# Sample attention: branch weights applied to the branch products instead of the exponentials

**Profile.** How to read it: one execution, slowest core, us unless ns; L and a number is a source line. 1 busy time by engine, 2 the same in 40 slices (tenths; PEclk the granted TensorE clock), 3 DMA queues, 4 the chain that set the end, 5 groups by cost and what they waited for, 6 DMA issues and landing times.

```text
span 1253.8 us, 25140 instructions
## 1 busy us (share of the span) xinstructions
PE 1215.7 (97%) x9256; PEld 1085.7 (87%) x9256; DVE 827.2 (66%) x1512; ACT 585.6 (47%) x1051; POOL 193.5 (15%) x379
## 2 busy tenths in 40 slices
PE   5999999999999999999989998999999999999997
PEld 3899999999999999997556667989999999988775
DVE  2787777776433375242588876688888888733466
ACT  3365555554211145253467554246565566532443
POOL 3000000000000037642391160041000000041000
PEclk9999999999999989999999999979999999999999
DMA  9935555555732255668251074523333323393563
GB/s 295 281 106 183 160 177 165 175 168 158 237 89 77 79 132 121 158 165 248 65 151 37 19 224 113 186 99 95 96 102 95 98 85 92 107 297 124 167 185 127
DMA packets 222258, 179.85 MB, mean 143 GB/s; under 512 B 48200, under 2 KB 199544, under 8 KB 222089
## 3 DMA queue, kind: packets, MB, share of 16 engines
q1 hardware_dynamic: 215265, 160.28, 43.5%
q0 software_dynamic: 6896, 18.35, 4.9%
HBM read 169.47 MB, written 13.35 MB: 146 GB/s over the span
## 4 chain that ended last, share of the span: by engine, by line
PE 88%; DVE 6%; ACT 3%; issue 1%; DVEq 1%; DMA 1%; SPq 0%; POOL 0%; ACTq 0%; POOLq 0%
PE ps L1489 34%; PE ps L367 22%; PE ps L1090 11%; PE ps L326 3%; PE ps L2994 2%; PE ps L2169 2%; PE ps L1660 2%; PE ps L2186 1%; PE ps L2982 1%; PE ps L309 1%; PE ps L1712 1%; PE ps L2159 1%; PE ps L447 1%; PE ps L2278 1%; PE ps L3193 1%
## 5 line engine op out<-in xcount | busy, mean ns | idle before, releaser
L1489 PE MATMUL ps<-UH,WH 128*128 128x288 f32 x640 | 190.4, 298 | 1.3 <-DVE RS L1587 1.3
L1489 PE MATMUL ps<-UH,WL 128*128 128x288 f32 x640 | 188.7, 295 | 0.0
L1489 PE MATMUL ps<-UL,WH 128*128 128x288 f32 x640 | 188.4, 294 | 0.0
L1489 PE MATMUL ps<-TB,WH 128*128 128x288 f32 x800 | 161.8, 294 | 0.0
L1437 DVE TENSOR_TENSOR WL<-RAW,WH 128x512 fp32r<-128x512 f32 x160 | 110.1, 688 | 34.8 <-ACT WH L1432 34.7
L1489 PEld LDWEIGHTS ps<-TB,WH 128*128 128x128 f32 x800 | 128.3, 187 | 0.0
L1489 PEld LDWEIGHTS ps<-UH,WH 128*128 128x128 f32 x640 | 120.1, 188 | 7.9 <-DVE T L1574 3.7
L286 DVE TENSOR_TENSOR WL<-RAW,WH 128x1024 fp32r<-128x1024 f32 x53 | 66.0, 1247 | 84.8 <-ACT WH L282 82.9
L1489 PEld LDWEIGHTS ps<-UL,WH 128*128 128x128 f32 x640 | 120.2, 188 | 0.0
L1489 PEld LDWEIGHTS ps<-UH,WL 128*128 128x128 f32 x640 | 120.1, 188 | 0.0
L282 ACT ACTIVATE WH<-RAW 128x1024 fp32r<-128x1024 f32 x53 | 55.9, 1056 | 136.3 <-PE ps L367 125.9
(11 more groups left out here) (458 smaller groups left out, 2673.8 us busy)
## 6 DMA issues: line engine op xcount, KB each, us to landing
AW<-in_w_ada_dram SPq DMA_DIRECT2D x42, 512.0 KB, 4.5
RAW<-in_w_ffn_in_dram SPq DMA_DIRECT2D x80, 256.0 KB, 2.9
RAW<-in_w_ffn_out_dram SPq DMA_DIRECT2D x36, 512.0 KB, 3.8
RAW<-in_w_ffn_in_dram SPq DMA_DIRECT2D x28, 512.0 KB, 3.9
AR<-in_w_ada_dram SPq DMA_DIRECT2D x7, 1024.0 KB, 11.2
RAW<-in_w_ffn_out_dram SPq DMA_DIRECT2D x16, 448.0 KB, 3.7
AR<-in_w_ada_dram SPq DMA_DIRECT2D x14, 512.0 KB, 6.3
RAW<-in_w_in_dram SPq DMA_DIRECT2D x28, 256.0 KB, 4.0
```

The costliest lines, as they stand in the source:

```text
L1489: mm = nc.tensor.matmul(acc(bank), W[g % 4][:, k * P:(k + 1) * P], R[:, k, :], start=(k == 0 and z == 0 and i in (0, 1, 3)), stop=(k == HK ...
```

**Timings so far.**

- runs: 1252.92, 1253.32, 1254.31 us; median 1253.32
- profiled execution: 1255.44 us, its span on the core 1253.8 us
- TensorE matmul busy: 1215.7 us, 97%
- VectorE busy: 827.2 us, 66%
- ScalarE busy: 585.6 us, 47%
- sample attention, from the first key transposition to the projection's start: 716.1 to 772.2 us
- L2596, scaling of SX by VectorE in that stage: 12 operations, 0.49 us each, 5.9 us
- L2564, masking pass (drop_block) on VectorE: 4 operations, 1.08 us each

**Task.**

```python
p_c = masked_softmax(s_c, d_c >= 0)
o_c = jnp.einsum('bgrqc,bgcd->bgrqd', p_c.astype(vc.dtype), vc)
...
o_s = jnp.einsum('bgrqk,bgqkd->bgrqd', p_s.astype(vs.dtype), vs)
...
o_w = jnp.einsum('bgrqk,bkgd->bgrqd', p_w.astype(vw.dtype), vw)
o = g[0] * o_c + g[1] * o_s + g[2] * o_w
...
mix = jnp.concatenate([pool_out, nsa_out], axis=-1) @ p['w_out']
```

**Change tried.** VectorE no longer scales SX; TensorE transposes the exponentials as soon as ScalarE has made them. The products of the selected branch, the window branch and the compressed branch go to three groups of 128 columns of bank 7, one after the other. VectorE still forms the weights WS (now both in one operation, in one of two buffers). ScalarE evicts the first group with the first weight as scale. VectorE then multiplies the second group by the second weight and adds, and adds the third group (the compressed branch, whose probabilities carry their weight already). In VectorE's order this sum of pair p stands behind the bias of pair p+1, and for the last pair ahead of the low parts.

```diff
@@ -2250,7 +2249,7 @@
                 for k, c0 in enumerate((0, 512, XW0)):
                     f = fill("T", p, k)
                     ring_wait(pe, f)
-                    pe.wait_ge(pw_ready, 3 * p + k + 1)
+                    pe.wait_ge(xs_exp, 2 * p + 1 + k // 2)
                     for j in range(4):
                         mm = nc.tensor.transpose(ps[:, ring_bank(f), j * P:(j + 1) * P], SX[:, c0 + j * P:c0 + (j + 1) * P],
                                                  IDN[:, :])
@@ -2273,19 +2272,20 @@
                     pe.wait_ge(vnw_in, 32)
                 for k in range(4):
                     evac_wait(pe, fill("T", p, k))
-                def both(probs, values, start=False, stop=False):
+                def both(c, probs, values, start=False, stop=False):
                     for b in range(2):
-                        mm = nc.tensor.matmul(ps[64 * b:64 * b + 64, 7, 0:P], probs[:, 64 * b:64 * b + 64], values[:, b],
-                                              start=start, stop=stop)
+                        mm = nc.tensor.matmul(ps[64 * b:64 * b + 64, 7, c * P:(c + 1) * P], probs[:, 64 * b:64 * b + 64],
+                                              values[:, b], start=start, stop=stop)
                     return mm
-                both(SPCG[0:CS, p * P:(p + 1) * P], VCN[0:CS, 2 * p:2 * p + 2, :], start=True)
+                def new(c):
+                    return both(c, SPT[0:NI, (NPG + 4 + c) * P:(NPG + 5 + c) * P], VNW[0:NI, 2 * p:2 * p + 2, c, :], stop=True)
                 for j in range(NPG):
-                    both(SPT[:, j * P:(j + 1) * P], VPG[p][:, :, j, :])
+                    both(0, SPT[:, j * P:(j + 1) * P], VPG[p][:, :, j, :], start=(j == 0))
+                new(0)
                 for j in range(4):
-                    both(SPT[:, (NPG + j) * P:(NPG + j + 1) * P], VWIN[p][:, :, j, :])
-                for c in range(2):
-                    mm = both(SPT[0:NI, (NPG + 4 + c) * P:(NPG + 5 + c) * P], VNW[0:NI, 2 * p:2 * p + 2, c, :], stop=(c == 1))
-                mm.then_inc(sav_done, 1)
+                    both(1, SPT[:, (NPG + j) * P:(NPG + j + 1) * P], VWIN[p][:, :, j, :], start=(j == 0))
+                new(1)
+                both(2, SPCG[0:CS, p * P:(p + 1) * P], VCN[0:CS, 2 * p:2 * p + 2, :], start=True, stop=True).then_inc(sav_done, 1)
 
             def turn_out(p):
                 f = fill("O", p, 0)
@@ -2420,7 +2420,8 @@
 
             def sample_out(p):
                 act.wait_ge(sav_done, p + 1)
-                nc.scalar.activation(OW, ps[:, 7, 0:P], ACT.Copy).then_inc(so_c, 1)
+                act.wait_ge(pw_ready, p + 1)
+                nc.scalar.activation(OW, ps[:, 7, 0:P], ACT.Copy, scale=WS[p % 2][:, 0:1]).then_inc(so_a, 1)
 
             def out_evac(p):
                 f = fill("O", p, 0)
@@ -2585,15 +2586,19 @@
                 nc.vector.tensor_tensor_reduce(out=SX[:, XW0:XW0 + WIN], in0=ps[:, 2, :], in1=WBI[:, 0:WIN], scale=1.0, scalar=NMB,
                                                op0=ALU.add, op1=ALU.min, accum_out=NMW).then_inc(xs_ready, 1)
 
-            def sample_weight(p, c):
-                dve.wait_ge(xs_exp, 2 * p + c + 1)
-                w = WS[:, c:c + 1]
-                nc.vector.reciprocal(w, SSUM[:, c:c + 1])
+            def sample_weight(p):
+                w = WS[p % 2]
+                dve.wait_ge(xs_exp, 2 * p + 2)
+                nc.vector.reciprocal(w, SSUM)
                 nc.vector.drain()
-                nc.vector.tensor_tensor(w, w, GR[:, p, c + 1:c + 2], ALU.mult)
+                nc.vector.tensor_tensor(w, w, GR[:, p, 1:3], ALU.mult).then_inc(pw_ready, 1)
+
+            def sample_sum(p):
+                dve.wait_ge(so_a, p + 1)
+                nc.vector.scalar_tensor_tensor(out=OW2, in0=ps[:, 7, P:2 * P], scalar=WS[p % 2][:, 1:2], in1=OW,
+                                               op0=ALU.mult, op1=ALU.add)
                 nc.vector.drain()
-                for c0, c1 in ((XW0, XWN),) if c else ((0, 512), (512, XW0)):
-                    nc.vector.tensor_scalar(SX[:, c0:c1], SX[:, c0:c1], w, None, ALU.mult).then_inc(pw_ready, 1)
+                nc.vector.tensor_tensor(OW, ps[:, 7, 2 * P:3 * P], OW2, ALU.add).then_inc(so_c, 1)
 
             dve.wait_ge(av_done, 2 * NU)
             nc.vector.tensor_copy(BD[:, 0:LSEL], SBI[:, 0:LSEL])
@@ -2607,8 +2612,7 @@
             for n in range(3):
                 mix_evac(dve, n // 2, n % 2)
             for p in range(4):
-                sample_weight(p, 0)
-                sample_weight(p, 1)
+                sample_weight(p)
                 if p < 3:
                     drop_block(p + 1)
                     if p:
@@ -2621,6 +2625,7 @@
                 if p < 3:
                     bias_slc(p + 1)
                     bias_win(p + 1)
+                sample_sum(p)
             for m in range(KT):
                 n = T if m < 4 else TP
                 dve.wait_ge(uh_done, KT * 2 + m + 1)
@@ -2747,7 +2752,7 @@
         KPG, KWIN = ([pages(v[q]) for v in (KA, KV, KA, KB)] for q in range(2))
         VPG, VWIN = ([pages(v[q]) for v in (VA, VN, VC, KV)] for q in range(2))
         K_PAIR = V_PAIR = 16 * 2 * (NPG + 1)
-        SSUM, WS = RS[:, 512:514], RS[:, 514:516]
+        SSUM, WS = RS[:, 512:514], (RS[:, 514:516], RS[:, 536:538])
         NMA, NMB, NMS, NMW = (RS[:, 516 + k:517 + k] for k in range(4))
         SCP = RS[:, 0:256].rearrange("p (a c) -> p a c", a=4)[:, :, 0:CS]
         SCG = RS[:, 256:512].rearrange("p (a c) -> p a c", a=4)[:, :, 0:CS]
@@ -2755,7 +2760,7 @@
         NMC, WC4 = RS[:, 520:524], RS[:, 524:528]
         MNI, JM = RS[:, 528:532], RS[:, 532:536]
         IM, IM2 = MU[:, 160:160 + 4 * NBLK], MU[:, 232:232 + 4 * NBLK].rearrange("p (a j) -> p a j", a=4)
-        OW = MU[:, 416:416 + P]
+        OW, OW2 = MU[:, 416:416 + P], T2[:, 0, 0:P]
         EQ = MU[:, 304:360].rearrange("p (a j) -> p a j", a=4)
         DR = MU[:, 360:416].rearrange("p (a j) -> p a j", a=4)
 
@@ -2773,6 +2778,7 @@
         ss_mm, xs_ready, xs_exp, pw_ready = sem("ss_mm"), sem("xs_ready"), sem("xs_exp"), sem("pw_ready")
         r_t, r_a, r_d = sem("r_t"), sem("r_a"), sem("r_d")
         cmp_mm, cmp_v, cmp_a = sem("cmp_mm"), sem("cmp_v"), sem("cmp_a")
+        so_a = sem("so_a")
         sav_done, so_c, uh_tail = sem("sav_done"), sem("so_c"), sem("uh_tail")
```

More of the change, by code:

```diff
@@ L224, in build @@
         x_t = sem("x_t")
-        ada_ready = sem("ada_ready")
         bt_ready = sem("bt_ready")
```

**After the run.** The kernel needs nearly the same time, 0.49% more.

| | before | after |
|---|---|---|
| median | 1254.38 us (6 runs, 1252.92 to 1257.10) | 1261.05 us (6 runs, 1259.01 to 1262.48) |
| ratio | 1 | 1.0049, 95% interval 1.0037 to 1.0061 |
| profiled execution, its span | 1255.44, 1253.8 us | 1262.48, 1260.8 us |
| VectorE busy | 827.2 us | 822.6 us |
| TensorE matmul busy | 1215.7 us | 1218.1 us |

The kernel is 0.49% slower, about 6.1 us by the ratio (the medians are 6.67 us apart). The stretch in the last row is the better measure for what follows: it holds all that the change touches, and leaves out the start of the kernel, which differed by 2.50 us between the two profiled executions before the change acts. Of the 7.0 us between the spans, 5.50 us lie in the stretch; 2.50 us lie ahead of it, and 1.0 us came back behind it.

A forecast was written before the change was run, and what follows sets the result against it. The prediction took TensorE to set the time, so nothing gives lost time back: 2.4 + 0.7 + 2.8 = 5.9 us slower, for 1259.2 us, between 1256.3 and 1262.8 us.

The forecast's parts named there:

- Taking the scaling passes away helps only where TensorE waits: Sample attention: three scaling passes per pair, 0.49 us each, leave VectorE; TensorE waited only for the second key eviction, 0.33 us.
- The chain of waits: Way to be not slower: if it rightly leads through scaling passes, VectorE is 1.5 us lighter per pair; about 1253.5 us.
- Two rounds lose 1.2 us each by waiting for the fifth key bank: Key transpositions: key evictions start 1.2 us later behind the sum, TensorE's fifth key bank waits in two rounds; 2.4 us.
- A sum takes 0.7 us: VectorE after ScalarE's eviction: two passes and a drain, estimated at 0.7 us from ScalarE's 0.28 us 128x128 eviction.
- the 0.7 us of the third output counts in full: After the third pair, the transposition of the output waits for the sum; 0.7 us, with nothing to give it back.
- The end of the stage loses 2.8 us because the low parts stand behind the last sum: Start of the projection: 5.15 us of low parts no longer run beside the last products; fifth step 2.8 us later.

**Why the prediction was right, and where its steps were off.**

The forecast was 1259.2 us against 1253.3, 5.9 us slower. The change made the kernel 0.49% slower (interval 0.37 to 0.61%), about 6.1 us, of which 5.50 us lie between the first key transposition and the fifth step of the projection (the stretch, 59.39 us before and 64.89 after). The main cause is the place of the new sum in VectorE's order: it waits for the end of a pair's products while work that does not depend on it stands behind it. With the sums of the first three pairs moved behind the next pair's weights and masking pass, and nothing else changed, the stretch fell by 2.79 us, from 64.89 to 62.10, and the ratio to before from 1.0049 to 1.0022, with intervals that don't overlap. With the last sum also moved, behind the low parts (the low halves of the projection's input, which VectorE forms), the stretch was 61.69 us. With no sums at all it was 60.03 us.

The Trainium skill, page "PSUM — Partial Sum Buffer", section "Engine vs sequencer instructions", says that the queues of ScalarE and VectorE are strict FIFO. The trace agrees: VectorE stood idle for 2.87 us ahead of the sum, and for the last 1.84 us of it the next pair's exponentials were complete, while the weights and the masking pass of 1.08 us waited their turn behind the sum.

By ScalarE's evictions of the four pairs' products, the stretch divides so:

| piece | forecast, us | measured, us |
|---|---|---|
| up to the first pair's eviction | 0 | 0.15 |
| from there to the third pair's eviction, two rounds | 2.4 | 2.71 |
| from there to the last pair's eviction | 0.7 | -0.15 |
| from there to the fifth step of the projection | 2.8 | 2.79 |
| sum | 5.9 | 5.50 |

The total is this near in part by luck: a term that the forecast left out, the slower products, made up for part of a term that came to nothing. Step by step:

- Taking the scaling passes away helps only where TensorE waits: right. With the sums left out, so that the gain, the new order of the products and the scaled eviction remained, the kernel took 1254.14 us, ratio 0.9995 (0.9985 to 1.0004). What the gain took away were the two waits for a key bank, about 0.2 us each in the key transpositions (3.19 and 3.14 us before, 2.97 without sums). The chain of waits, which the profile follows back from the last instruction, had led through the scaling passes, and it misled: they ended beside a TensorE that was still busy.
- Two rounds lose 1.2 us each by waiting for the fifth key bank: right. From ScalarE's eviction to the first key eviction it took 1.27 and 1.15 us longer, and TensorE's weight load for that bank waited 1.60 us instead of 0.33 in the first of these rounds.
- A sum takes 0.7 us: right. Its passes take 0.35 and 0.29 us, 0.63 us from its start to VectorE's next operation (777.30 to 777.93). ScalarE's eviction also grew, from 0.28 to 0.37 us, when its scale became a per-row weight; this was not foreseen. The Trainium skill, page "ScalarE: Activation LUTs", section "What ACT_TABLE_LOAD costs", says that each per-partition pointer operand adds about 93 ns to such an instruction; the trace agrees, with 89 ns (278 to 367 ns).
- TensorE works without a pause worth naming, so the 0.7 us of the third output counts in full: this step failed in the last pair. Before, TensorE waited 0.92 and 1.27 us there, and the granted clock behind these waits was 0.58 of full speed over 3 us of the products, near its lower level (1.2 of 2.4 GHz). The third output came 0.85 us later after the change, more than the 0.7 forecast, but from it to the last eviction it took 8.47 us instead of 9.47. The low clock now fell on the twelve transpositions behind that output, which took 2.76 us instead of 1.49, and the wait of 0.92 us that had followed them was gone; the products ran at 1.00 and took 4.11 us instead of 5.25.
- The end of the stage loses 2.8 us because the low parts stand behind the last sum: the size is right, 6.58 - 3.79 = 2.79 us, and the reason is only one of two. Late low parts cost 2.05 us by themselves: in a kernel without sums the stretch went from 60.03 to 62.08 us when only their start was held back. But when they were moved ahead of the last sum in the changed kernel, the stretch stayed at 64.86 us. The output transposition then still paused for the sum, for 1.76 us, and the projection's first steps ran at the low clock behind that pause (matmul pairs 0.48 us apart, not 0.26). Two delays lay over each other, each nearly enough for the whole.
- Not in the sum: the products in their new order, 0.15 us more in each pair at full clock.

By differences of the stretch from run to run, the 5.50 us are these:

| what | us | from |
|---|---|---|
| the first three sums ahead of work that does not need them | 2.79 | moving them alone, 64.89 to 62.10 |
| the low parts behind the last sum, once the first sums are moved | 0.41 | moving both, 62.10 to 61.69 |
| the sums between the products and the output transposition, wherever they stood | 1.66 | leaving them out, 61.69 to 60.03 |
| order of the products, scaled eviction and the clock in the last pair, less the gain of the scaling | 0.64 | without sums against before, 60.03 to 59.39 |

The pieces depend on the order in which they are taken away, as the low parts show. Each stretch comes from one profiled execution, and the times do not show the 0.41 us (1257.51 and 1257.48 us). The place where the clock is low also differs between these kernels, and the last two rows hold what that cost or gave back: without the sums it was low in the last pair's products, with both moves at the projection's start. What puts the low clock into one stretch of work rather than another was not tested, so the 1.0 us that came back is read from the two traces and not shown by an experiment.

**What to carry to other kernels.**

Work that is moved behind a long producer brings its wait along: on an engine with a fixed order, put what does not need that work ahead of it, above all what frees buffers for the engine that sets the time. Count a removed operation as a gain only where the busy engine waits for it; the chain of waits alone doesn't tell, since it goes through operations that end beside a busy engine. And when taking away a delay shows nothing, another may lie over it: test the suspect by itself, where the other is gone.

**What the runs showed that was not expected.**

- Pauses of like length left TensorE's clock alone or lowered it. In the changed kernel, TensorE's waits of 1.37 and 1.20 us for a key bank were followed by a granted clock of 1.00; waits of 1.31 us at the output transpositions were followed by 0.57 and 0.52. With the first three sums moved behind the masking pass and the last behind the low parts, waits of 1.31, 0.92 and 1.27 us in a row were followed by products at a granted clock of 1.00 (32 matmuls in 1.97 us), and the clock fell only after the next wait, of 1.62 us.
- The same 60 matmuls of a pair's products took 3.89 us instead of 3.74 in the new order, in which groups with 8, 63 and 128 rows alternate more often. The trace shows 0.17 us of issue ahead of the weight load at each change; that the changes are the whole of the 0.15 us was not tested.
